# Norm sums spread over the four column quarters of the array, and the state-space inputs with operands exchanged

**Profile.** How to read it: one execution, slowest core, us unless ns; L and a number is a source line. 1 busy time by engine, 2 the same in 40 slices (tenths; PEclk the granted TensorE clock), 3 DMA queues, 4 the chain that set the end, 5 groups by cost and what they waited for, 6 DMA issues and landing times.

```text
span 3443.1 us, 41083 instructions
## 1 busy us (share of the span) xinstructions
PE 3035.6 (88%) x17622; PEld 2505.6 (73%) x17622; DVE 1644.1 (48%) x2523; ACT 986.0 (29%) x1496; POOL 85.1 (2%) x131
## 2 busy tenths in 40 slices
PE   7988787899977969999887789999999989876899
PEld 7974476777777948888644468887888868773798
DVE  5675253267755653332435443333433243675554
ACT  3311231122233332222324432222222223223443
POOL 0012200000000000000000000000000000000000
PEclk9998898899998979999988899999999999887999
DMA  5549842333423422223210022223222223100253
GB/s 201 181 130 316 263 138 101 114 111 136 147 89 130 145 85 98 98 80 104 101 52 1 1 74 98 94 84 103 86 98 76 96 102 135 37 28 1 98 176 130
DMA packets 63637, 373.54 MB, mean 108 GB/s; under 512 B 11336, under 2 KB 12840, under 8 KB 28576
## 3 DMA queue, kind: packets, MB, share of 16 engines
q1 hardware_dynamic: 53744, 350.77, 29.8%
q0 software_dynamic: 7376, 19.62, 1.9%
q10 hardware_dynamic: 2336, 0.52, 0.1%
HBM read 365.16 MB, written 3.29 MB: 107 GB/s over the span
## 4 chain that ended last, share of the span: by engine, by line
PE 83%; DVE 10%; DMA 3%; ACT 3%; issue 1%; POOL 0%; DVEq 0%; ACTq 0%; POOLq 0%
PE bank L274 18%; PE bank L276 18%; PE bank L275 18%; PE bank L1202 3%; DMA ring<-in_ada_s 2%; PE bank L789 2%; PE bank L581 2%; PE bank L2064 2%; PE bank L2554 1%; PE bank L2547 1%; DVE st L2119 1%; DVE w_lo L261 1%; PE bank L1290 1%; PE bank L1790 1%; PE bank L2087 1%; PE bank L290 1%
## 5 line engine op out<-in xcount | busy, mean ns | idle before, releaser
L261 DVE TENSOR_TENSOR w_lo<-ring,w_hi 128x1024 fp32r<-128x1024 f32 (+3 forms) x527 | 572.0, 1093 | 708.1 <-ACT w_hi L253 706.8
L274 PE MATMUL bank<-x_hi,w_hi 128*128 128x256 f32 (+1 forms) x2480 | 842.3, 340 | 58.6 <-DVE x_lo L340 36.7
L275 PE MATMUL bank<-x_lo,w_hi 128*128 128x256 f32 (+1 forms) x2480 | 836.2, 337 | 0.0
L276 PE MATMUL bank<-x_hi,w_lo 128*128 128x256 f32 (+1 forms) x2480 | 836.0, 337 | 0.0
L253 ACT CAST w_hi<-ring 128x1024 fp32r<-128x1024 f32 (+3 forms) x527 | 491.3, 943 | 912.5 <-PE bank L276 812.2
L274 PEld LDWEIGHTS bank<-x_hi,w_hi 128*128 128x128 f32 x2480 | 472.9, 191 | 114.6 <-issue 24.3
L275 PEld LDWEIGHTS bank<-x_lo,w_hi 128*128 128x128 f32 x2480 | 472.9, 191 | 50.7 <-issue 1.2
L276 PEld LDWEIGHTS bank<-x_hi,w_lo 128*128 128x128 f32 x2480 | 473.0, 191 | 49.1
L274 PE MATMUL bank<-u_hi,w_hi 128*128 128x512 f32 (+1 forms) x704 | 263.9, 375 | 3.1 <-DVE w_lo L261 3.0
L276 PE MATMUL bank<-u_hi,w_lo 128*128 128x512 f32 (+1 forms) x704 | 255.4, 363 | 0.0
L275 PE MATMUL bank<-u_lo,w_hi 128*128 128x512 f32 (+1 forms) x704 | 255.3, 363 | 0.0
(11 more groups left out here) (520 smaller groups left out, 3929.0 us busy)
## 6 DMA issues: line engine op xcount, KB each, us to landing
ring<-in_ada_s SPq DMA_DIRECT2D x40, 1024.0 KB, 10.4
ring<-in_conv_in SPq DMA_DIRECT2D x32, 1024.0 KB, 4.8
ring<-in_ada_r SPq DMA_DIRECT2D x32, 1024.0 KB, 4.9
ring<-in_f00a SPq DMA_DIRECT2D x22, 1024.0 KB, 4.9
ring<-in_f01a SPq DMA_DIRECT2D x22, 1024.0 KB, 4.9
ring<-in_f10a SPq DMA_DIRECT2D x22, 1024.0 KB, 4.9
ring<-in_f11a SPq DMA_DIRECT2D x22, 1024.0 KB, 4.9
ring<-in_ple SPq DMA_DIRECT2D x32, 640.0 KB, 3.9
```

Of the source, the lines that this page charges most:

```text
L261: dve.tensor_tensor(fr(lo[:, 0:w]), self.ring[:, c % NS, at:at + w], hi[:, 0:w], SUB).then_inc(*self.lo_done.up())
L274: pe.matmul(out, wh, xh, start=start and k == 0, stop=False)
L275: pe.matmul(out, wh, xl, start=False, stop=False)
L276: mm = pe.matmul(out, wl, xh, start=False, stop=stop and end)
```

**Timings so far.**

- time, median of 3 runs: 3446.1 us (3444.36 to 3446.59)
- the profiled execution's own time: 3444.41 us
- its span: 3443.1 us
- TensorE products busy: 3035.6 us, 88%
- VectorE busy: 1644.1 us, 48%
- ScalarE busy: 986.0 us, 29%
- mean granted TensorE clock: 0.935 of full speed
- chain that ended last, by engine: TensorE 83%, VectorE 10%, DMA 3%, ScalarE 3%, issue 1%

**Task.**

```python
def rms_norm(x, g):
    xf = x.astype(jnp.float32)
    y = xf * lax.rsqrt(jnp.mean(xf * xf, axis=-1, keepdims=True) + EPS)
    return (y * g.astype(jnp.float32)).astype(x.dtype)

def modulate(h, shift, scale):
    return h * (1 + scale[:, None, :]) + shift[:, None, :]

def half_ffn(h, g, shift, scale, gate, w1, w3, w2):
    return h + 0.5 * gate[:, None, :] * swiglu(modulate(rms_norm(h, g), shift, scale), w1, w3, w2)

# mixer_ab, project(): the compressed keys and values
kv = (rms_norm(bkv, b_kvn) @ b_wukv).reshape(b, n, B_HEADS, B_NOPE + B_VDIM)

# s5_mixer: the inputs of the states, 64 groups of 16 channels
bu = jnp.einsum("blgh,gph->blgp", ug, b_bar)
states = lax.associative_scan(_ssm_combine, (a_seq, bu), axis=1)[1]
```

**Change tried.** A sum over features is now made by four products of 32 columns of ones, each for a quarter of the tokens, into the four quarters of the bank's partitions; scale, root and reciprocal work on a quarter of the columns. Four products with a matrix that has a single row of ones each bring the result back to all partitions in the bank, from where VectorE reads it. VectorE's step of weight rounding that stood between the scale and the reciprocal now stands after the reciprocal, and ScalarE takes the root of a one-column tile ahead of the seventh square. The same is done for the compressed keys. In the state-space layer the 16 products of a round take the signals as weights (32 columns, four quarters) and the matrices as moving data; ScalarE copies the bank out, and four transposes turn it back.

```diff
@@ -178,6 +178,7 @@
         self.H = r(KT, N, name="H")
         self.cols = r(NCOL, name="cols")
         self.ident, self.ones, self.blk64 = (r(P, name=n) for n in ("ident", "ones", "blk"))
+        self.junk = r(1, name="junk")
         self.row = r(512, name="row")
         self.mod = r(DEPTH2 * 9 * KT * 2, name="mod")
         self.cond = self.mod[:, 0:KT * 32].rearrange("p (k n) -> p k n", n=32)
@@ -627,15 +628,15 @@
     RPr, RPi = r(SL, G), r(SL, G)
     b1f, b2f = flat(raw[:, 0, :, :, :]), flat(raw[:, 1, :, :, :])
     b1, b2 = (b.rearrange("p (g h) -> p g h", g=G) for b in (b1f, b2f))
-    YC = flat(W)
+    YC, VC = flat(W), flat(ZB)
     X, XZ = raw[:, 0, :, :, :], raw[:, 1, :, :, :]
     m2 = flat(raw)
     p1 = t2[:, 0:4 * G].rearrange("p (a g) -> p a g", g=G)
     Zs = H[:, :, T:N]
     sc1, sc2 = t["scratch_u"], t["scratch_y"]
     yf, uf = YF.rearrange("p m s c -> p m (s c)"), UF.rearrange("p m s c -> p m (s c)")
-    s = m.signals(pe="u_in_mm glu turned v_done k_done w_done z_done y_done y_turned",
-                  act="u_out z_silu cond dt er_exp trig rot_bank zc yc yp gelu gate",
+    s = m.signals(pe="u_in_mm glu turned v_done v_turned k_done w_done z_done y_done y_turned",
+                  act="u_out z_silu cond dt er_exp trig rot_bank vc zc yc yp gelu gate",
                   dve="dt_th trig_in ab ca rot back y_sum",
                   pool="zeroed tt0", pdma="par", dma="toe_a toe_b u_wrote_a u_wrote_b u_in_a u_in_b y_wrote y_in", adma="yl_wrote yl_in")
     u_wrote, u_in, toe = (s.u_wrote_a, s.u_wrote_b), (s.u_in_a, s.u_in_b), (s.toe_a, s.toe_b)
@@ -732,9 +733,19 @@
             pe.wait_ge(*s.rot_bank.at(fill(i, 3, 0) + 1))
             if i:
                 pe.wait_ge(*s.rot.at(i))
-            for g in range(BG):
-                mm = pe.matmul(bank[3][:, SC * g:SC * g + SC], ABT[:, g, :], UP[:, BG * i + g, :], start=True, stop=True)
+            for b in range(4):
+                for j in range(4):
+                    g = 4 * b + j
+                    mm = pe.matmul(bank[3][SC * j:SC * j + SC, P * b:P * b + P], UP[:, BG * i + g, :], ABT[:, g, :],
+                                   start=True, stop=True)
             mm.then_inc(*s.v_done.up())
+        def inputs_turned(i):
+            pe.wait_ge(*s.vc.at(i + 1))
+            for b in range(4):
+                mm = pe.transpose(bank[3][:, P * b:P * b + P], VC[:, P * b:P * b + P], m.ident)
+            mm.then_inc(*s.v_turned.up())
 
         def local(i):
             pe.wait_ge(*s.ca.at(i + 1))
@@ -794,6 +805,7 @@
         ada_tensor(m, ada, 1)
         inputs(0)
         ada_tensor(m, ada, 2)
+        inputs_turned(0)
         local(0)
         ada_tensor(m, ada, 2)
         for i in range(3):
@@ -805,6 +817,7 @@
             ada_tensor(m, ada, 2)
             inputs(i + 1)
             ada_tensor(m, ada, 2)
+            inputs_turned(i + 1)
             turned_back(i)
             ada_tensor(m, ada, 2)
             local(i + 1)
@@ -845,6 +858,12 @@
                 if i and b == 0:
                     act.wait_ge(*s.v_done.at(i))
                 act.copy(flat(ABT[:, 4 * b:4 * b + 4, :]), bank[n % 3][:, :]).then_inc(*s.rot_bank.up())
+        def leave_inputs(i):
+            act.wait_ge(*s.v_done.at(i + 1))
+            if i >= 2:
+                act.wait_ge(*s.y_done.at(i - 1))
+            act.copy(VC, bank[3][:, :]).then_inc(*s.vc.up())
 
         def leave_local(i):
             KS = kernels(i)
@@ -883,6 +902,7 @@
             act.activation(yf[:, two, :], yf[:, two, :], ACT.Gelu_apprx_tanh).then_inc(*s.gelu.up())
 
         leave_turned(0)
+        leave_inputs(0)
         leave_local(0)
         for i in range(4):
             if i < 3:
@@ -891,6 +911,8 @@
                 ada_scalar(m, ada, 1)
             if i:
                 leave_outputs(i - 1)
+            if i < 3:
+                leave_inputs(i + 1)
             act.wait_ge(*s.z_done.at(i + 1))
             if i:
                 act.wait_ge(*s.y_done.at(i))
@@ -1034,7 +1056,7 @@
 
         def turn_in(i):
             step()
-            dve.wait_ge(*s.v_done.at(i + 1))
+            dve.wait_ge(*s.v_turned.at(i + 1))
             if i:
                 dve.wait_ge(*s.w_done.at(i))
             v = bank[3][:, :].rearrange("p (g c) -> p g c", g=BG)[:, :, 0:SC - 1]
@@ -1743,6 +1765,13 @@
                 gt = m5[:, l, 3 * k + 2, :, :]
                 op = dve.tensor_scalar(gt, gt, 0.5, None, MUL)
     op.then_inc(*m.finished.up())
+    m.pick = m.row.rearrange("p (q n) -> p q n", q=4)
+    dve.memset(m.pick, 0.0).then_inc(*V.did())
+    dve.wait_ge(*V.done())
+    for q in range(4):
+        op = dve.memset(m.pick[32 * q:32 * q + 1, q, :], 1.0)
+    op.then_inc(*V.did())
     m.retire(s, m.ada)
 
 
@@ -1767,13 +1796,31 @@
     return r
 
 
+def sum_quarters(m, bank, x, start, stop):
+    w = x.shape[1] // 4
+    for q in range(4):
+        mm = m.nc.tensor.matmul(bank[32 * q:32 * q + 32, 0:w], m.ones[:, 0:32], x[:, w * q:w * q + w],
+                                start=start, stop=stop)
+    return mm
+def bring_quarters(m, out, x):
+    w = out.shape[1] // 4
+    for q in range(4):
+        mm = m.nc.tensor.matmul(out[:, w * q:w * q + w], m.pick[:, q, :], x[:, 0:w], start=True, stop=True)
+    return mm
 class Norm:
 
 
 
     def __init__(self, m, l, s, nt):
         self.m, self.l, self.s, self.nt = m, l, s, nt
-        self.sig = m.signals(pe="summed", act="squared root hi", dve="rstd_in y lo")
+        self.sig = m.signals(pe="summed brought", act="squared root hi", dve="rstd_in rstd y lo")
         self.items = [(k, n) for k in range(KT) for n in range(nt // T)]
         self.bank = m.bank[7][:, 0:nt]
 
@@ -1782,13 +1829,19 @@
         act.wait_ge(*ready)
         if k >= 4:
             act.wait_ge(*g.summed.at(k - 3))
+        if k == KT - 2:
+            act.activation(m.junk, m.ones[:, 0:1], ACT.Sqrt)
         act.activation(m.ac[:, k % 4, 0:self.nt], m.H[:, k, 0:self.nt], ACT.Square).then_inc(*g.squared.up())
 
     def add(self, k):
         m, g, pe = self.m, self.sig, self.m.nc.tensor
         pe.wait_ge(*g.squared.at(k + 1))
-        pe.matmul(self.bank, m.ones, m.ac[:, k % 4, 0:self.nt], start=k == 0,
-                  stop=k == KT - 1).then_inc(*g.summed.up())
+        sum_quarters(m, self.bank, m.ac[:, k % 4, 0:self.nt], k == 0, k == KT - 1).then_inc(*g.summed.up())
+    def tensor(self):
+        g = self.sig
+        self.m.nc.tensor.wait_ge(*g.rstd.at(1))
+        bring_quarters(self.m, self.bank, self.m.rs).then_inc(*g.brought.up())
 
     def into(self, hi, lo):
         self.hi, self.lo = hi, lo
@@ -1803,7 +1856,7 @@
 
     def scalar(self):
         m, g, act = self.m, self.sig, self.m.nc.scalar
-        rs = m.rs[:, 0:self.nt]
+        rs = m.rs[:, 0:self.nt // 4]
         act.wait_ge(*g.rstd_in.at(1))
         act.activation(rs, rs, ACT.Sqrt).then_inc(*g.root.up())
         for i, (k, n) in enumerate(self.items):
@@ -1822,20 +1875,20 @@
 
     def vector(self, p1):
         m, g, dve, V, H = self.m, self.sig, self.m.nc.vector, self.m.V, self.m.H
-        rs = m.rs[:, 0:self.nt]
+        rs = m.rs[:, 0:self.nt // 4]
         dve.wait_ge(*g.summed.at(KT))
-        dve.tensor_scalar(rs, self.bank, 1.0 / D, RMS_EPS, MUL, ADD).then_inc(*g.rstd_in.up())
+        dve.tensor_scalar(rs, self.bank[:, 0:self.nt // 4], 1.0 / D, RMS_EPS, MUL, ADD).then_inc(*g.rstd_in.up())
+        dve.wait_ge(*g.root.at(1))
+        dve.reciprocal(rs, rs).then_inc(*g.rstd.up())
         m.rest_w(p1)
-        dve.wait_ge(*g.root.at(1))
-        dve.reciprocal(rs, rs).then_inc(*V.did())
-        dve.wait_ge(*V.done())
+        dve.wait_ge(*g.brought.at(1))
         ring = 4 * (self.nt // T)
         for i, (k, n) in enumerate(self.items):
             half = slice(n * T, n * T + T)
             if i >= ring:
                 dve.wait_ge(*g.lo.at(i - ring + 1))
             dve.scalar_tensor_tensor(m.ac[:, k % 4, half], H[:, k, half],
-                                     mod_col(m, self.l, 3 * self.s + 1, k, n), rs[:, half],
+                                     mod_col(m, self.l, 3 * self.s + 1, k, n), self.bank[:, half],
                                      MUL, MUL).then_inc(*g.y.up())
             if i >= 2:
                 self.rest(i - 2)
@@ -1883,6 +1936,7 @@
         return s.down.at(k + 1) if k < KT - 1 else end
 
     def tensor():
+        norm.tensor()
         for i in range(FT):
             j = i % 4
             if i >= 4:
@@ -2258,7 +2313,7 @@
     RA, RB = (b.con[:, P * k:P * k + P] for k in range(2))
     cosA, sinA, cosB, sinB = (b.con[:, 256 + T * k:256 + T * k + T] for k in range(4))
     ra, rb, col, cu = (RA, cosA, sinA), (RB, cosB, sinB), m.col, m.first_chunk["ukv"]
-    s = m.signals(pe="kv_sum bkn_mm bv_mm", act="kv_sq root sq bkn", dve="rstd_in kv bv")
+    s = m.signals(pe="kv_sum kv_brought bkn_mm bv_mm", act="kv_sq root sq bkn", dve="rstd_in kv_rstd kv bv")
```

(15 more changed lines are left out.)

**Outcome.** Faster: a run takes 0.8% less time than it did.

| | before | after |
|---|---|---|
| time, median | 3446.35 us (4 runs) | 3419.09 us (4 runs, 3416.03 to 3423.29) |
| ratio, 95% interval | | 0.992 (0.9906 to 0.9934) |
| the profiled execution's own time | 3444.41 us | 3423.29 us |
| its span | 3443.1 us | 3422.0 us |

The account below looks back on a forecast made before the run. TensorE was taken to bound the kernel where the norms' sums run. Stream adds 20, norm ends 13.5, first norm 4, compressed keys 2.5, state-space inputs 4 and clock 2 sum to 46 us, so 3400 us, range 3382 to 3420.

Parts of the forecast that it names:

- the largest term of the sum: Adds of squares inside TensorE streams: about 28 wide and 7 narrow ones save some 20 us of the chain.
- the price of an add inside a stream of TensorE products: Summing one 512-token row of squares in the norms: about 0.22 us in place of 0.86, as in the state-space layer.
- the clock: TensorE idles less before each stage, so its clock may fall less: 2 us gained.
- the ends of the five norms behind the first: Eviction, root and reciprocal at the modulated norms' ends get shorter: 2.5 us per wide norm, 1 for the narrow; 11 here.
- the step of weight rounding: At a norm's end, counted as a cost against the gain because it used to hide under the root; no separate size.
- the first norm: Its adds take 9.50 us where its squares alone need about 5: 4 us gained; 6.5 with its end.
- the keys: Norm of the compressed keys: gains about 2.5 us.
- the state-space inputs: State-space layer: products fall from 3.76 to about 0.9 us four times, plus 0.6 of transposes and copy; 4 us counted.
- the feared way to the other side: Products don't overlap, each add costs 1.2 us, transposes delay the state-space scan by 10 us: 3455 us; chance of slower 0.03.

**Why the prediction was right in direction and too large in size.**

The kernel is faster mainly because the norms are shorter: with the state-space layer put back and only the norms changed (the six modulated ones and that of the compressed keys) it took 3426.78 us against 3448.47, by the ratio 23.4 us (19.7 to 27.6) of the 27. The forecast was 46 us, so 3400 with a range of 3382 to 3420; the measured 3419.09 lies inside by 0.9 us. That is luck as much as insight: the largest term of the sum was almost three times too large, and only the width of the range took it in.

The step that failed is the price of an add inside a stream of TensorE products. An add sums one tile of squares; the forecast took it as 0.22 us in place of 0.86, from the state-space layer, where many products on 32 columns follow each other, and so 28 x 0.64 + 7 x 0.3 = 20 us. It measured 0.56 us in place of 0.87. Each add stands alone between products that use all 128 columns. There the narrow weights are loaded 0.32 us behind the start of the last wide product, when the next could have started at 0.23, and the wide ones wait in the same way behind the narrow products; the add before the change had its weights loaded under the product ahead. That 0.34 us of the 0.56 are a charge per visit to the narrow columns was shown by making two adds at a time: a pair cost 0.78 us, so 0.22 for the second and 0.34 for going there and back. The term is 7.2 us, not 20; there are also only 23 wide and 5 narrow adds inside streams, and the narrow ones gain nothing (0.43 and 0.44 us). With adds 128 columns wide again but the short ends kept (at the price of three more small evictions per norm), the kernel took 3440.88 us, some 19 us more than the whole change by the ratios, of which about 7 are the adds inside streams.

The Trainium skill states a drain in the page "TensorEngine Tiling (Array Packing)", section "Key Properties": changing the tiling mode, not just the tile, drains TensorE. The trace agrees, with weight loads idle for 0.35 us on entry and 0.20 on return. By the table under "Theoretical Speedup" on the same page of the Trainium skill, 32 columns give up to four times the speed; the second add of a pair reaches that (0.22 against 0.87), a single add in a stream does not.

The other step that missed is the clock. The forecast expected 2 us back, since TensorE idles less ahead of each stage. From the first norm on the unchanged work lost 3.1 us instead: TensorE still ran at half speed at some norm ends (the four products that bring the sum back to all partitions took 2.08 us at two of the five wide ones against 1.16 at the full clock), and in the attention, where nothing was changed, the same products took 82.5 us at a granted clock of 0.88 where they had taken 80.0 at 0.91. With the keys' norm alone put back as it was that loss stayed (83.0 us at 0.88), and its cause is open. Single traces also stand up to 5.8 us apart from the kernel before at 1255 us, ahead of the norms, so the size of a few microseconds at the clock is uncertain.

Right were the ends of the five norms behind the first: 10.6 us measured against 11, with the reciprocal at 0.95 us for 3.34, the eviction at 0.29 for 0.69, and these four products and one more handshake against them. One item of it had the wrong sign: the forecast counted the step of weight rounding as a cost, since it used to hide under the root. It now hides under the four products, and with it and the table load out of the way the time from the eviction to the reciprocal fell from 1.05 to 0.38 us. Right were the first norm (7.4 against 6.5) and the keys (2.5 against 2.5). For the state-space inputs the forecast took 4 of some 9 us saved on TensorE, since the chain there is weight transfers. With that layer alone changed the kernel was 6.5 us faster (interval 2.8 to 10); the DMA engines were busy 0.96 of that stretch before and 0.99 after, so by these shares little more was to be had. Of the feared way to the other side, products that don't overlap when they interrupt full-width ones and a delayed scan, the first came in part: the add did lose the overlap with its neighbours, but its four products overlapped each other, and it cost 0.56 us, not 1.2. A scan delayed by 10 us shows in no trace: with the new layer the first product behind the rounds came between 4.6 us earlier and 1.0 later than in the kernel before.

**What to carry to other kernels.**

Price a narrow product by its neighbours: 0.22 us among its like was 0.56 us between full-width ones, and a product half as long gained nothing. If narrow products must stand in a wide stream, gather them, since the charge of 0.34 us was paid per visit and not per product; here that was worth about 3 us by the trace, too little for the kernel's time to show. Work that stands alone at a stage's end (a reciprocal over 512 columns with all partitions alike) is the better target: the ends of the four wide norms behind the first became 2.0 to 2.9 us shorter, after paying for four products to bring the result back.

**What the runs showed of the hardware that was not expected.**

Weight loads that usually run under the product ahead did not when the column width changed: idle 0.35 us going from 128 to 32 columns, 0.20 us going back. The add of the kernel before is also an unsplit float32 product between products of rounded parts, but on all 128 columns; in the same place its weights were loaded under the product ahead and it cost 0.87 us, two records 0.43 apart, with no charge beside them. So the operands' type alone isn't the reason. The attention's same 436 products ran at a granted clock of 0.91 in the kernel before and 0.88 in the kernel after, 2.5 us longer, and the four experiment kernels with short norm ends lost 2.4 to 3.0 us there too, the one with the old ends nothing; no cause was found.
